# Stick-breaking heads in pairs: score products on two row parts, value products on two column parts, ten steps in place of twenty

## What was changed

The 16 heads go in 8 pairs through ten steps. In a step: sums of both heads of the pair before, values of the pair before that, scores of the new pair, and one or two dense tiles. Heads 2p and 2p+1 lie on partitions 0 to 63 and 64 to 127 of q and k, and their outputs on those of the output bank, as before; now the products of the two are issued alternately. Scores take four banks (0 to 3), q/k tiles share bank 4, the value products take bank 5 (0 and 2 for the last two pairs). The ring of `m` and `w` has four buffers, that of `ln` two. Both stages are changed.

```diff
-        qk(0, 0), qk(0, 1), v(0, 0), qk(1, 0), qk(1, 1), v(0, 1), qk(2, 0), qk(2, 1), v(1, 0), qk(3, 0), qk(3, 1), v(1, 1)
+        qk(0, 0), qk(0, 1), v(0, 0), v(0, 1), qk(1, 0), qk(1, 1), qk(2, 0), qk(2, 1), qk(3, 0), qk(3, 1), v(1, 0), v(1, 1)
...
-    QK_FILL = {1: (1, 0), 2: (1, 1), 5: (2, 0), 6: (2, 1), 9: (3, 0), 10: (3, 1)}
-    V_FILL = {0: (0, 0), 3: (0, 1), 8: (1, 0), 11: (1, 1)}
-    PROJ_FILL = {13: 0, 15: 1, 17: 2}
+    BEFORE = {2: (("qk", 1, 1),)}
+    BEHIND = {0: (("v", 0, 0),), 1: (("v", 0, 1), ("qk", 1, 0)), 2: (("qk", 2, 0),), 3: (("qk", 2, 1),), 4: (("qk", 3, 0),),
+              5: (("qk", 3, 1), ("v", 1, 0)), 6: (("v", 1, 1),), 7: (("proj", 0),), 8: (("proj", 1),), 9: (("proj", 2), ("proj", 3))}
...
+        def scores(p):
+            pair = (2 * p, 2 * p + 1)
+            pe.wait_ge(*self.on("qk_out", st, p // 2, 1))
...
+            for h in pair:
+                pe.matmul(self.stick_z(h)[:, 0:256], kT[rows_of(h), p, 0:P], qT[rows_of(h), p, :], start=True, stop=True)
+            for h in pair:
+                pe.matmul(self.stick_z(h)[:, 256:384], kT[rows_of(h), p, P:T], qT[rows_of(h), p, P:T], start=False, stop=True,
+                          skip_group_check=True).then_inc(*self.up("scores", st, h))
...
+        def values(p):
+            O, pair = self.stick_out(p), (2 * p, 2 * p + 1)
+            for h in pair:
+                pe.wait_ge(*self.on("w_masked", st, h))
+            pe.wait_ge(*self.on("v_act", st, p // 4))
+            pe.wait_ge(*self.on("v_dve", st, p // 4))
+            if p:
+                pe.wait_ge(*self.on("ol", st, p - 1))
+            for h in pair:
+                pe.matmul(O[rows_of(h), 0:256], v[:, 0, h * 64:h * 64 + 64], w_[h % 4][:, 0:256], start=True, stop=False)
+            for h in pair:
+                ins = pe.matmul(O[rows_of(h), P:T], v[:, 1, h * 64:h * 64 + 64], w_[h % 4][:, 256:384], start=False, stop=True)
+            ins.then_inc(*self.up("values", st, p))
...
+        for n in range(10):
+            if n == 7:
+                values(n - 2)
+            if 1 <= n < 9:
+                sums(2 * n - 2)
+                sums(2 * n - 1)
+            if 2 <= n and n not in (6, 7):
+                values(n - 2)
+            for f in self.BEFORE.get(n, ()):
+                fill(*f)
+            if n < 8:
+                scores(n)
+            for f in self.BEHIND[n]:
+                fill(*f)
+            if n == 6:
+                values(n - 2)
```

ScalarE, VectorE and GpSimd go through the same ten steps, each doing the work of two heads per step. On VectorE the two heads' `max` and `-2m+z` come first, then both additions:

```diff
+                for h in (2 * n, 2 * n + 1):
+                    z, m, ln = self.stick_z(h)[:, 0:384], m_[h % 4], ln_[h % 2]
...
+                    dv.tensor_scalar(m, z, 0.0, None, ALU.max).then_inc(*self.up("zm", st, h))
+                    dv.wait_ge(*self.on("zm", st, h))
+                    dv.scalar_tensor_tensor(ln, m, -2.0, z, ALU.mult, ALU.add).then_inc(*self.up("zl", st, h))
+                for h in (2 * n, 2 * n + 1):
+                    m, ln = m_[h % 4], ln_[h % 2]
+                    dv.wait_ge(*self.on("ln1p", st, h))
+                    dv.tensor_tensor(m, m, ln, ALU.add).then_inc(*self.up("m_sum", st, h))
```

More of the change, by code:

```diff
@@ L703, in ffn_dve, with stick_out, stick_z, qk_bank @@
         self.add_residual(dv, st, nxt, ("dn", l, NB - 1))
-    QK_FILL = {1: (1, 0), 2: (1, 1), 5: (2, 0), 6: (2, 1), 9: (3, 0), 10: (3, 1)}
-    V_FILL = {0: (0, 0), 3: (0, 1), 8: (1, 0), 11: (1, 1)}
-    PROJ_FILL = {13: 0, 15: 1, 17: 2}
+    BEFORE = {2: (("qk", 1, 1),)}
+    BEHIND = {0: (("v", 0, 0),), 1: (("v", 0, 1), ("qk", 1, 0)), 2: (("qk", 2, 0),), 3: (("qk", 2, 1),), 4: (("qk", 3, 0),),
+              5: (("qk", 3, 1), ("v", 1, 0)), 6: (("v", 1, 1),), 7: (("proj", 0),), 8: (("proj", 1),), 9: (("proj", 2), ("proj", 3))}
+    QK_ORDER = [(s, c) for s in range(4) for c in range(2)]
     def stick_bufs(self):
-        ring = [[self.ar[:, 6144 + 1152 * r + 384 * i:6144 + 1152 * r + 384 * i + 384] for i in range(3)] for r in range(3)]
-        return carve(self.ar, 0, 8, 256), carve(self.ar, 2048, 8, 256), carve(self.ar, 4096, 2, D), ring
+        m, w, ln = ([self.ar[:, o + 384 * i:o + 384 * i + 384] for i in range(n)] for o, n in ((6144, 4), (7680, 4), (9216, 2)))
+        return carve(self.ar, 0, 8, 256), carve(self.ar, 2048, 8, 256), carve(self.ar, 4096, 2, D), (m, ln, w)
+    def stick_out(self, p):
+        return self.B[{6: 0, 7: 2}.get(p, 5)]
+    def stick_z(self, h):
+        return self.B[h % 4]
+    def qk_bank(self, s, c):
+        return self.B[5 if (s, c) == (0, 1) else 4]
     def stick_pe(self, pe, st, early=None):
         qT, kT, v, (m_, _, w_) = self.stick_bufs()
-        B, O = self.B, self.B[3]
+        B = self.B
         def qk(s, c):
             w = self.tile(pe, "qk", st, s, c)
-            if s:
-                pe.wait_ge(*self.on("qk_out", st, s - 1, c))
+            n = self.QK_ORDER.index((s, c))
+            if n >= 2:
+                pe.wait_ge(*self.on("qk_out", st, *self.QK_ORDER[n - 1 if n > 2 else 0]))
             for m in range(2):
-                ins = self.feat_major(pe, w, m, 8, B[4 + c][:, m * 256:(m + 1) * 256], self.xh, self.xl,
+                ins = self.feat_major(pe, w, m, 8, self.qk_bank(s, c)[:, m * 256:(m + 1) * 256], self.xh, self.xl,
                                       xl_of=st if s == c == m == 0 else None)
@@ L733, in vals, with rows_of @@
                 if early:
-                    pe.wait_ge(*self.on("conv_in", 1))
+                    pe.wait_ge(*self.on("sg_ws", 1))
             ins = self.tok_major(pe, w, 4, 4 * s, 8, self.xh, self.xl, [[B[6][:, :]], [B[7][:, :]]], 512)
             ins.then_inc(*self.up("tile", "v", st, blk, s))
[L738 to L745, removed]
+        def rows_of(h):
+            return slice(64 * (h % 2), 64 * (h % 2) + 64)
+        def scores(p):
+            pair = (2 * p, 2 * p + 1)
+            pe.wait_ge(*self.on("qk_out", st, p // 2, 1))
+            if p >= 2:
+                for h in pair:
+                    pe.wait_ge(*self.on("w_exp", st, h - 4))
+            for h in pair:
[3 more added lines that the diff above has]
+                          skip_group_check=True).then_inc(*self.up("scores", st, h))
         def sums(h):
-            z, m = B[h % 3], m_[h % 3]
+            z, m = self.stick_z(h), m_[h % 4]
             pe.wait_ge(*self.on("m_masked", st, h))
@@ L753, in sums, with fill @@
                       skip_group_check=True).then_inc(*self.up("sums", st, h))
[L755 to L763, removed]
+        def values(p):
[8 more added lines that the diff above has]
+                pe.matmul(O[rows_of(h), 0:256], v[:, 0, h * 64:h * 64 + 64], w_[h % 4][:, 0:256], start=True, stop=False)
+            for h in pair:
+                ins = pe.matmul(O[rows_of(h), P:T], v[:, 1, h * 64:h * 64 + 64], w_[h % 4][:, 256:384], start=False, stop=True)
+            ins.then_inc(*self.up("values", st, p))
+        def fill(what, *key):
+            if what == "proj":
+                more = [("qk_out", st, 3, 1), ("v_act", st, 1), ("v_dve", st, 1), ("ol", st, 5)]
+                self.out_proj_pe(pe, st, key[0], more)
+            else:
+                (qk if what == "qk" else vals)(*key)
         pe.wait_ge(*self.on("const", "ntri"))
@@ L767, in stick_pe @@
         qk(0, 1)
[L768 to L773, removed]
-                scores(n)
[L775 to L781, removed]
+        for n in range(10):
[9 more added lines that the diff above has]
+            if n < 8:
+                scores(n)
+            for f in self.BEHIND[n]:
+                fill(*f)
+            if n == 6:
+                values(n - 2)
             if early:
                 early(n)
-        self.out_proj_pe(pe, st, 3)
     def stick_act(self, ac, st, early=None):
         qT, kT, v, (_, ln_, w_) = self.stick_bufs()
-        B, O = self.B, self.B[3]
+        B = self.B
         def qk(s, c):
@@ L791, in qk @@
             ac.wait_ge(*self.on("tile", "qk", st, s, c))
-            bv = B[4 + c][:, :].rearrange("p (a b) -> p a b", b=256)
+            bv = self.qk_bank(s, c)[:, :].rearrange("p (a b) -> p a b", b=256)
             if c == 0:
@@ L796, in qk, with fill @@
                 ac.activation(kT[:, 2 * s:2 * s + 2, :], bv, ACT_F.Copy).then_inc(*self.up("qk_out", st, s, c))
[L798 to L820, removed]
+        def fill(what, *key):
+            if what == "proj":
+                self.cut_hi(ac, ("proj", st, key[0]))
+            elif what == "qk":
+                qk(*key)
+            else:
+                blk, s = key
                 self.cut_hi(ac, ("v", st, blk, s))
@@ L824, in stick_act, with high @@
                     ac.activation(v[:, 0, blk * 512:(blk + 1) * 512], B[6][:, :], ACT_F.Copy).then_inc(*self.up("v_act", st, blk))
-            if n in self.PROJ_FILL:
-                self.cut_hi(ac, ("proj", st, self.PROJ_FILL[n]))
-        self.cut_hi(ac, ("proj", st, 3))
+        def high(p):
+            ac.wait_ge(*self.on("values", st, p))
```

(85 more changed lines are left out.)

## The computation

```python
def stick_breaking_attention(xn, w_qkv, w_o):
    qkv = (xn @ w_qkv).reshape(B, L, 3, SB_HEADS, SB_HEAD_DIM)
    q = qkv[:, :, 0] * (SB_HEAD_DIM ** -0.5)
    ...
    for i in range(L // Q_BLOCK):                 # two blocks of 128 queries
        z = jnp.einsum('bthd,bshd->bhts', qb, kb)
        mask = s_pos[None, :] < t_pos[:, None]
        log_1m = jnp.where(mask, jax.nn.log_sigmoid(-z), 0.0)
        log_w = jax.nn.log_sigmoid(z) + lax.cumsum(log_1m, axis=3, reverse=True) - log_1m
        w = jnp.where(mask, jnp.exp(log_w), 0.0)
        blocks.append(jnp.einsum('bhts,bshd->bthd', w, vb))
    return o @ w_o
```

## The kernel as it stood

| | before |
|---|---|
| time, median of 3 runs | 1774.14 us (1769.8 to 1775.07) |
| profiled execution, own time | 1769.3 us |
| its span | 1767.6 us |
| PE busy | 1708.4 us (97%) |
| DVE busy | 1142.8 us (65%) |
| ACT busy | 890.7 us (50%) |
| POOL busy | 329.5 us (19%) |
| granted TensorE clock, mean | 0.993 |
| moved by DMA | 286.21 MB |

### Profiler output for the unedited kernel

How to read it: one execution, slowest core, us unless ns; L and a number is a source line. 1 busy time by engine, 2 the same in 40 slices (tenths; PEclk the granted TensorE clock), 3 DMA queues, 4 the chain that set the end, 5 groups by cost and what they waited for, 6 DMA issues and landing times.

```text
span 1767.6 us, 30010 instructions
## 1 busy us (share of the span) xinstructions
PE 1708.4 (97%) x12938; PEld 1560.6 (88%) x12938; DVE 1142.8 (65%) x1622; ACT 890.7 (50%) x1172; POOL 329.5 (19%) x387
## 2 busy tenths in 40 slices
PE   8999999999999997999999999999989899999998
PEld 7888999898999997799998887999978788899998
DVE  5556779756776679576666555767675657654545
ACT  5445554544556564455555544545544446443444
POOL 0211689601370006200000112010005000000000
PEclk9999999999999998999999999999999999999999
DMA  7334556554554563445555332755535521465551
GB/s 257 122 120 132 186 173 231 185 191 158 176 168 167 175 201 116 141 159 191 191 174 176 128 119 75 237 169 191 188 119 185 161 86 52 164 204 179 190 191 48
DMA packets 203396, 286.21 MB, mean 162 GB/s; under 512 B 6432, under 2 KB 162272, under 8 KB 203264
## 3 DMA queue, kind: packets, MB, share of 16 engines
q1 hardware_dynamic: 197584, 272.25, 46.7%
q0 software_dynamic: 2224, 5.75, 1.4%
q10 hardware_dynamic: 3456, 6.29, 1.0%
HBM read 279.03 MB, written 5.24 MB: 161 GB/s over the span
## 4 chain that ended last, share of the span: by engine, by line
PE 84%; DVE 9%; ACT 3%; issue 2%; POOL 1%; DMA 0%; ACTq 0%; SPq 0%; POOLq 0%; DVEq 0%
PE ps L106 83%; DVE wlo L118 3%; ACT arena L112 2%; ACT whi L112 1%; DVE arena L118 1%; PE ps L109 1%; DVE arena L136 1%; DVE xres L118 1%; DVE arena L124 1%; POOL arena L118 1%; POOL sm L118 1%; DVE arena L121 1%; DVE sm L121 0%; DVE arena L127 0%; DVE ol L118 0%
## 5 line engine op out<-in xcount | busy, mean ns | idle before, releaser
L118 DVE TENSOR_TENSOR wlo<-raw,whi 128x2048 fp32r<-128x2048 f32 (+2 forms) x259 | 602.9, 2335 | 296.3 <-ACT whi L112 296.2
L106 PE MATMUL ps<-xh,whi 128*128 128x256 f32 x2288 | 653.1, 285 | 5.3 <-DVE wlo L118 2.4
L106 PE MATMUL ps<-xl,whi 128*128 128x256 f32 x2288 | 648.6, 283 | 0.0
L106 PE MATMUL ps<-xh,wlo 128*128 128x256 f32 x2288 | 648.5, 283 | 0.0
L112 ACT ACTIVATE whi<-raw 128x2048 fp32r<-128x2048 f32 (+2 forms) x259 | 491.4, 1900 | 236.1 <-PE ps L106 233.7
L106 PEld LDWEIGHTS ps<-xh,whi 128*128 128x128 f32 x2288 | 439.9, 192 | 14.8 <-issue 8.6
L106 PEld LDWEIGHTS ps<-xl,whi 128*128 128x128 f32 x2288 | 440.2, 192 | 1.6
L106 PEld LDWEIGHTS ps<-xh,wlo 128*128 128x128 f32 x2288 | 440.1, 192 | 0.0
L106 PE MATMUL ps<-whi,oh 128*128 128x512 f32 (+1 forms) x640 | 249.2, 389 | 4.9 <-DVE ol L118 2.5
L106 PE MATMUL ps<-wlo,oh 128*128 128x512 f32 (+1 forms) x640 | 247.1, 386 | 0.0
L106 PE MATMUL ps<-whi,ol 128*128 128x512 f32 (+1 forms) x640 | 246.7, 385 | 0.0
(11 more groups left out here) (150 smaller groups left out, 1730.6 us busy)
## 6 DMA issues: line engine op xcount, KB each, us to landing
raw<-in_ffn_w_up SPq DMA_DIRECT2D x88, 1024.0 KB, 5.1
raw<-in_ffn_w_down SPq DMA_DIRECT2D x44, 1024.0 KB, 4.9
raw<-in_sb_w_qkv SPq DMA_DIRECT2D x23, 1024.0 KB, 5.3
raw<-in_w_ffn_in SPq DMA_DIRECT2D x22, 1024.0 KB, 5.1
raw<-in_w_in SPq DMA_DIRECT2D x19, 1024.0 KB, 5.3
raw<-in_w_ffn_out SPq DMA_DIRECT2D x11, 1024.0 KB, 4.9
raw<-in_sb_w_o SPq DMA_DIRECT2D x8, 1024.0 KB, 4.8
raw<-in_sg_w_in SPq DMA_DIRECT2D x8, 1024.0 KB, 5.2
```

What stands on the lines that cost most here:

```text
L106: return NOP if self.e is None else self.e.matmul(*a, **k)
L118: return NOP if self.e is None else self.e.tensor_tensor(*a, **k)
```

## Forecast, written ahead of the run

TensorE, busy 97% of the span, was taken to bound the kernel where the change acts. From 1774 us, 20 us of hidden TensorE time came off and 4 us of net waits were added: about 1758 us, range 1747 to 1768 us.

## Measured

The edit saved 1.3% of the run time.

| | before | after |
|---|---|---|
| time, median | 1772.49 us (1769.8 to 1775.07, 4 runs) | 1748.63 us (1747.89 to 1750.59, 4 runs) |
| ratio to before | | 0.9869, 95% interval 0.9852 to 0.9886 |
| profiled execution, own time | 1769.3 us | 1749.17 us |
| its span | 1767.6 us | 1747.4 us |
| PE busy | 1708.4 us (97%) | 1684.5 us (96%) |

The kernel is faster by 1.3%. (The median of before is of one run more than the table ahead of the prediction.) The two profiled executions differ by 20.2 us in span, the medians by 23.9 us; the interval of the ratio covers both. Nearly all of the difference in span lies in the two stick-breaking stages. From the first score product to the first product of the next norm, the first stage went from 154.51 - 26.59 = 127.92 us to 143.87 - 26.52 = 117.35 us, the second from 1094.91 - 970.20 = 124.71 us to 1074.95 - 959.22 = 115.73 us: 19.5 us together.

What follows compares the result with a forecast made beforehand.

Steps and rivals of the forecast that it cites:

- some 20 us of TensorE time hidden by overlap: Scores and value products of both stages: 1.2 to 1.6 us saved per pair, 16 pairs, 19 to 26 us, taken as 20.
- a net 4 us of new waits: TensorE in both stages: 6 us of new waits, of which some 2 us replace waits that the kernel before has too.
- the mechanism that was named: Scores and value products: products on different array parts overlap, taking away TensorE time, 1.2 to 1.6 us per pair.
- how much overlaps: Per pair: at least 0.44 us hidden for scores and as much for values, up to 0.66 us each if overlap is complete.
- The cost of 0.3 us for going into and out of the array parts: Value and score products: about 0.3 us per head for entering and leaving small array parts, paid once instead of twice per pair.
- The sums, which the prediction had left as they were: Sums in the stick-breaking stages: said to stay, like the dense tiles and the loads, with no saving counted.
- Three waits a stage: Scores behind q/k tile (1,1), values of pair 4, values of pair 5: about 1 us each, 3 us per stage.
- 2 us of earlier waits going: Both stages: some 2 us of the 6 us of new waits replace waits that the kernel before has too.
- The head's own chain: Chain from the first max: 3.3 us for a head, some 4.8 us for a pair, covered by a dense tile of 5.7 us.
- The way in which the kernel might have become slower: Pairs hardly overlap and TensorE idles 1 us in most steps between scores and sums: about 1782 us; chance of slower 0.05.

## Afterwards

### Why the prediction was right, and where its sizes were off

The prediction said 1758 us (1747 to 1768) from two terms: some 20 us of TensorE time hidden by overlap, and a net 4 us of new waits. The kernel took 1748.63 us. It is faster by the mechanism that was named. Of the sizes, the saving was 27 us instead of 20, the net waits were 2.8 us instead of 4, and a slower clock behind the waits cost 5.3 us that the sum did not have. The larger miss was in the first, and the third takes back a part of it, so the number came nearer than the missed saving alone would have left it: that part is luck.

**The main cause.** The score products of two neighbouring heads lie on different row parts of the array, their value products on different column parts, and issued next to each other they run at the same time. Before, the scores of one head took 0.85 us and its values 0.80 us from start to start; after, those of two heads take 0.85 and 0.80 us. The 16 heads of a stage took 25.5 us of TensorE's time for both kinds before (the values of the last two heads were neighbours already), and 8 x 0.85 + 8 x 0.80 = 13.2 us after: 24.6 us less in both stages, in a kernel where TensorE is busy 97% of the span. Two runs show it from both sides. With the ten steps kept but three quarters of the pairs taken apart by other products between the two heads, the kernel took 1767.7 us, 0.9977 of before (0.9959 to 0.9995). With the twenty steps of before kept and only the value products paired, it took 1759.8 us, 0.9917 of before (0.9897 to 0.9937): 0.83% of the 1.31%, and by the profiled spans 10.5 of the 20.2 us. The scores were not paired alone; their share is read from the trace, 0.85 us for two heads instead of for one.

**The step that was mis-sized: how much overlaps.** The prediction took instructions to start in order, each head's in twos, so that a third or so of a pair's products would be hidden, or one head's wholly at the best (19 to 26 us), and took 20 us. Everything of the second head is hidden: a pair costs what one head cost. Even the trace of before held the answer: the values of the last two heads stood next to each other there already, and took 0.88 us together, where those of one head took 0.86 us. The prediction also counted that pair, one in each stage, among those that would gain, which it could not. The order inside the pair does not matter either. With the first head's four instructions ahead of the second head's four the kernel took 1750.8 us (0.9867 of before, 0.9848 to 0.9885, the changed kernel having 0.9869), and a pair still took 0.80 us. The cost of 0.3 us for going into and out of the array parts was paid once instead of twice, as said: the values and scores of two heads take 1.65 us together, of which 1.32 us are their products. The sums, which the prediction had left as they were, also gained from standing side by side: those of two heads took 16.15 / 8 = 2.02 us on average before, and 1.85 us side by side, some 2.7 us over both stages.

**The waits: right in place, wrong in both sizes.** Three waits a stage were named, about 1 us each, 6 us in both stages, with 2 us of earlier waits going: the scores behind q/k tile (1,1), the values of pair 4 behind the last v tile, the values of pair 5 behind pair 4. They are there with 0.69, 2.67 and 1.02 us, 8.8 us in both stages; but 6.0 us of waits of before are gone (3.6 us in the first stage, 2.4 us in the second), so the net is 2.8 us and not 4. The middle one is larger since VectorE has a 2.29 us weight subtraction in its order ahead of the copy that TensorE needs. With the copy put first, that wait was 0.98 us, and the one behind it grew from 1.02 to 1.55 us. The head's own chain, expected at 4.8 us for a pair and covered by a dense tile, cost nothing, as forecast.

**What was left out: the clock.** At the waits of 2.67 and 1.02 us the granted clock goes from 1.00 to about half for some 7 us, in the first stage still within the wait of 2.67 us (0.50 from 109.0 us, the wait ends at 109.55), in the second just behind it. In the second stage the sums behind them take 3.62 instead of 1.84 us and the two value pairs 1.23 + 1.48 instead of 0.87 + 0.80 us; in the first the sums take 2.96 us and the values 1.55 + 1.48 us. Together that is 1.8 + 1.0 + 1.1 + 1.4 = 5.3 us. With the copy first, in the execution that was profiled, the clock stayed at 1.00 in one stage and was 0.76 in the other, the waits were 2.3 us shorter, and the span was 5.4 us shorter. Over all its runs that kernel took 1742.7 to 1749.4 us, against 1747.9 to 1750.6 us, so its gain in the median is not shown.

**The account.** Over both stages: 24.6 us of scores and values saved and 2.7 us of sums; 2.8 us of waits added (5.07 us in each stage, against 4.26 and 3.11 us before); 5.3 us of slow clock. That is 24.6 + 2.7 - 2.8 - 5.3 = 19.2 us, against 19.5 us measured between the stages' ends and 20.2 us between the two spans. The medians differ by 23.9 us, within an interval of 20 to 26. That the rest lies between executions is likely, but not shown: the profiled execution of before is among its shorter ones, and of 13 later runs of that kernel, seven took 1769.2 to 1773.0 us at mean granted clocks of 0.993 and 0.994, and six took 1774.8 to 1777.2 us at 0.990 and 0.991.

The way in which the kernel might have become slower, little overlap and a wait of 1 us in most steps, did not come: outside the three places, and 0.69 us ahead of the first scores that was there before too, TensorE goes from tile to heads and back without a wait until the end of the stage.

### What to carry to other kernels

Where TensorE is the limit and products use half of its rows or columns, put two of them on different parts next to each other, with nothing on the whole array between; in which order the instructions of the two stand was of no account here. Look then at what each wait in the new order does to the granted clock: here the slow stretches cost 5.3 us beside the 7.4 us of the waits ahead of them. A copy that TensorE is about to need is worth trying ahead of work on VectorE that is needed a step later; here it took 1.7 us off one wait and put 0.5 us on the next.

### What the hardware showed unexpectedly

Eight fp32 value instructions of two heads took 0.80 us both alternately and head by head, so an instruction for one array part does not wait for all those ahead of it that go to another part. Value products on half of the columns and score products on half of the rows, put one after the other in turn, hid nothing: 16 instructions took 3.28 us, against 1.65 us with each kind by itself.

The clock behind short waits is less regular. Waits of 2.67 and 1.02 us halved it in both stages, in the changed kernel and in the one with its products issued head by head. In the one profiled execution that there is of each, 0.98 and 1.55 us left it in one stage and took it to 0.76, averaged over 7 us, in the other, and 1.62 and 1.02 us left it at 1.00 in both. That does not show that the order of the kernel decides this: the kernel with the waits of 0.98 and 1.55 us had runs at mean clocks of 0.994 and of 0.991, some 5 us apart.
